# NSA and MoBA heads of a two-model kernel: probabilities turned three steps behind their scores, and the output projection begun among the last pairs

**Trace summary.** How to read it: one execution, slowest core, us unless ns; L and a number is a source line. 1 busy time by engine, 2 the same in 40 slices (tenths; PEclk the granted TensorE clock), 3 DMA queues, 4 the chain that set the end, 5 groups by cost and what they waited for, 6 DMA issues and landing times.

```text
span 2772.4 us, 42926 instructions
## 1 busy us (share of the span) xinstructions
PE 2667.0 (96%) x17035; PEld 2362.0 (85%) x17035; DVE 1944.3 (70%) x3518; ACT 1336.7 (48%) x2155; POOL 317.7 (11%) x191
## 2 busy tenths in 40 slices
PE   7999999999999999999999999999999899899997
PEld 7889999998888889799999988888787678786776
DVE  4667988975555654769988855556666769656588
ACT  4434544444545533435554445555335457453475
POOL 0005940000000001139600000000011000000000
PEclk9999999999999999999999999999999999999999
DMA  6354554455555644335544555656541469522486
GB/s 221 93 198 125 176 168 159 160 162 181 193 194 192 220 164 155 122 128 179 175 155 158 160 180 193 194 194 201 182 145 25 151 225 355 172 84 88 164 300 236
DMA packets 175415, 480.04 MB, mean 173 GB/s; under 512 B 27232, under 2 KB 43504, under 8 KB 175216
## 3 DMA queue, kind: packets, MB, share of 16 engines
q1 hardware_dynamic: 172048, 474.34, 51.6%
q10 hardware_dynamic: 3168, 2.97, 0.4%
HBM read 475.67 MB, written 1.57 MB: 172 GB/s over the span
## 4 chain that ended last, share of the span: by engine, by line
PE 81%; issue 9%; DVE 5%; POOL 2%; ACT 2%; DMA 0%; ACTq 0%; POOLq 0%; SPq 0%; DVEq 0%
PE ps L135 80%; POOL ring_rest L155 2%; PE ps L138 1%; DVE big L163 1%; DVE spl L155 1%; ACT big L141 1%; DVE st L183 1%; ACT whi L141 1%; DVE xb L163 0%; POOL big L155 0%; ACT spl L141 0%; DVE big L155 0%; ACT xr L141 0%; DVE xr L155 0%; DMA ring<-in_w_mem_kv_dram 0%
## 5 line engine op out<-in xcount | busy, mean ns | idle before, releaser
L141 ACT ACTIVATE whi<-ring 128x1024 fp32r<-128x1024 f32 x512 | 542.5, 1060 | 687.1 <-PE ps L135 686.8
L135 PE MATMUL ps<-xr,whi 128*128 128x256 f32 x4096 | 749.5, 285 | 11.2 <-POOL ring_rest L155 10.7
L155 DVE TENSOR_TENSOR ring_rest<-ring,whi 128x1024 fp32r<-128x1024 f32 x412 | 503.7, 1223 | 319.5 <-ACT whi L141 319.5
L135 PEld LDWEIGHTS ps<-xr,whi 128*128 128x128 f32 x4096 | 639.5, 192 | 14.1 <-DVE big L189 8.6
L135 PE MATMUL ps<-whi,Ar 128*128 128x512 f32 x2048 | 631.9, 390 | 4.5 <-DVE Ar L155 4.5
L135 PE MATMUL ps<-xr,ring_rest 128*128 128x256 f32 x2048 | 580.1, 283 | 0.0
L155 DVE TENSOR_TENSOR spl<-ring,spl 128x1024 fp32r<-128x1024 f32 (+3 forms) x384 | 435.5, 1163 | 102.8 <-ACT spl L141 92.7
L135 PEld LDWEIGHTS ps<-whi,Ar 128*128 128x128 f32 x2048 | 385.1, 188 | 84.9 <-DVE Ar L155 4.9
L141 ACT ACTIVATE spl<-ring 128x1024 fp32r<-128x1024 f32 (+3 forms) x384 | 373.2, 1008 | 87.5 <-PE ps L135 76.2
L135 PE MATMUL ps<-ring_rest,Ar 128*128 128x512 f32 x1024 | 399.1, 390 | 0.0
L135 PEld LDWEIGHTS ps<-xr,ring_rest 128*128 128x128 f32 x2048 | 393.7, 192 | 0.0
(11 more groups left out here) (135 smaller groups left out, 2338.1 us busy)
## 6 DMA issues: line engine op xcount, KB each, us to landing
ring<-in_peer_u_dram SPq DMA_DIRECT2D x256, 512.0 KB, 3.5
ring<-in_peer_v_dram SPq DMA_DIRECT2D x256, 512.0 KB, 3.6
ring<-in_moe_gate_up_dram SPq DMA_DIRECT2D x128, 512.0 KB, 5.0
ring<-in_moe_w_down_dram SPq DMA_DIRECT2D x64, 512.0 KB, 5.1
ring<-in_peer_w_q_dram SPq DMA_DIRECT2D x32, 512.0 KB, 5.1
ring<-in_sb_w_in_dram SPq DMA_DIRECT2D x24, 512.0 KB, 4.5
ring<-in_ab_w_in_dram SPq DMA_DIRECT2D x20, 512.0 KB, 6.0
ring<-in_w_out_dram SPq DMA_DIRECT2D x16, 512.0 KB, 4.7
```

Of the source, the lines that this page charges most:

```text
L135: return self.e.matmul(o, l, r, start=start, stop=stop)
L141: return self.e.activation(o, i, f, **k)
L155: return self.e.tensor_tensor(o, a, b, op)
```

**Timings so far.**

| | us |
|---|---|
| median of 3 runs (2773.86, 2774.64, 2785.14) | 2774.64 |
| the profiled execution's own time | 2774.07 |
| its span, first to last instruction | 2772.4 |
| TensorE matmuls busy | 2667.0 |
| TensorE weight loads busy | 2362.0 |
| VectorE busy | 1944.3 |
| ScalarE busy | 1336.7 |
| POOL busy | 317.7 |
| DMA, mean over the span | 173 GB/s |
| mean granted TensorE clock | 0.987 |

**Task.**

```python
def nsa_moba_mixer(x, positions, w_in, w_out, ...):
    proj = x @ w_in
    qa, kc, vc, ksl, vsl, kw, vw, ga, qm, km, vm = jnp.split(proj, EVEN_SPLITS, axis=-1)
    ...
    o_a = nsa_attention(...)        # gates[0]*compressed + gates[1]*selected + gates[2]*window
    o_b = moba_attention(...)
    return jnp.concatenate([o_a, o_b], axis=-1) @ w_out

x = layer_norm(DEEPNORM_ALPHA * x + mix, ln_mix_g[layer], ln_mix_b[layer])
```

**Change tried.**

- `pair_pe`, `pair_dve` and `pair_act`: transposes and copy of a pair come three steps behind its scores, not two; out four, not three; store five, not four; the factor two, not one.
- Scores use banks 0 to 3, turned probabilities 6 and 7. A fourth buffer for probabilities (`pair_p`), eight places for the row statistics.
- `busy` is called in steps 0, 1 and 2 only.
- The pair loops end at step 22. A new function `nsa_finish` runs the steps that are left, and among them turns the quarters and projects.
- The first output weights are split among the pairs: rounding behind ScalarE's steps 0 and 1, rests behind VectorE's steps 2 and 3.
- No barrier and no fillers between pairs and projection.

```diff
--- before.py
+++ after.py
@@ -859,6 +859,8 @@
                 return
             if stage == "gla":
                 gla_finish(e, name, following)
+            elif stage == "nsa":
+                nsa_finish(e, name, following)
             elif stage == "stick":
                 stick_finish(e, name, following)
             else:
@@ -2149,7 +2151,7 @@
         KEYS = ((0, 128), (128, 384))
 
         def score_bank(i):
-            return (0, 1, 6, 7)[i % 4]
+            return i % 4
 
         def copied(i):
             return vec if i % 3 == 0 else acted
@@ -2158,7 +2160,8 @@
             return scr[:, 10928 + 384 * (i % 3):11312 + 384 * (i % 3)]
 
         def pair_p(i):
-            return scr[:, 12080 + 384 * (i % 3):12464 + 384 * (i % 3)]
+            a = (12080, 12464, 12848, 7344)[i % 4]
+            return scr[:, a:a + 384]
 
         def pair_pt(i):
             return scr[:, 15066 + 384 * (i % 2):15450 + 384 * (i % 2)]
@@ -2167,7 +2170,7 @@
             return scr[:, 6832 + 128 * (i % 4):6960 + 128 * (i % 4)].rearrange("p (t e) -> p t e", t=2)
 
         def pair_stat(i, a):
-            return st[:, 8 * (i % 4) + 2 * a:8 * (i % 4) + 2 * a + 2]
+            return st[:, 8 * (i % 8) + 2 * a:8 * (i % 8) + 2 * a + 2]
 
         def pair_pe(pe, s):
             if s < NP and s % 2 == 0:
@@ -2182,16 +2185,16 @@
                             ins.then_inc(*psum.next(("pair_scores", i)))
                 for i in (s, s + 1):
                     give(pe, score_bank(i), (vec, ("pair_max", i)))
-            i = s - 2
+            i = s - 3
             if 0 <= i < NP:
-                b = 2 + i % 2
+                b = 6 + i % 2
                 take(pe, b)
                 pe.wait_ge(*acted.at(("pair_exp", i)))
                 for k in range(3):
                     ins = tp(pe, bank(b)[:, 128 * k:128 * k + 128], pair_p(i)[:, 128 * k:128 * k + 128])
                 ins.then_inc(*psum.next(("pair_turned", i)))
                 give(pe, b, (copied(i), ("pair_copied", i)))
-            i = s - 3
+            i = s - 4
             if 0 <= i < NP:
                 j, b, PT = pairs[i], 4 + i % 2, pair_pt(i)
                 take(pe, b)
@@ -2203,7 +2206,7 @@
                 give(pe, b, (vec, ("pair_stored", i)))
 
         def pair_dve(dve, s):
-            i = s - 4
+            i = s - 5
             if 0 <= i < NP:
                 j, f = pairs[i], pair_stat(i, 2)
                 held = mix[:, :, j["col"]:j["col"] + 64] if j["gate"] is None else pair_held(i)
@@ -2223,7 +2226,7 @@
                     d = slice(*KEYS[t])
                     dve.add_min(pair_s(i)[:, d], bank(b)[:, d], (C("causal"), caus1)[t], -0.125,
                                 pair_stat(i, 0)[:, t:t + 1]).then_inc(*vec.next(("pair_max", i, t), ("pair_max", i)))
-            i = s - 1
+            i = s - 2
             if 0 <= i < NP:
                 j = pairs[i]
                 dve.wait_ge(*acted.at(("pair_exp", i)))
@@ -2231,29 +2234,29 @@
                 if j["gate"] is not None:
                     dve.wait_ge(*vec.at(("pair_factor", i)))
                     dve.tensor_tensor(pair_stat(i, 2), pair_stat(i, 2), j["gate"], ALU.mult).then_inc(*vec.next(("pair_factor", i)))
-            i = s - 2
+            i = s - 3
             if 0 <= i < NP and copied(i) is vec:
                 dve.wait_ge(*psum.at(("pair_turned", i)))
                 if i >= 2:
                     dve.wait_ge(*psum.at(("pair_out", i - 2)))
-                dve.tensor_copy(pair_pt(i), bank(2 + i % 2)[:, 0:384]).then_inc(*vec.next(("pair_copied", i)))
+                dve.tensor_copy(pair_pt(i), bank(6 + i % 2)[:, 0:384]).then_inc(*vec.next(("pair_copied", i)))
 
         def pair_act(act, s):
             i = s - 1
             if 0 <= i < NP:
-                if i >= 3:
-                    act.wait_ge(*psum.at(("pair_turned", i - 3)))
+                if i >= 4:
+                    act.wait_ge(*psum.at(("pair_turned", i - 4)))
                 for t in range(2):
                     d = slice(*KEYS[t])
                     act.wait_ge(*vec.at(("pair_max", i, t)))
                     act.activation(pair_p(i)[:, d], pair_s(i)[:, d], ACT.Exp, bias=pair_stat(i, 0)[:, t:t + 1], scale=-1.0,
                                    accum_out=pair_stat(i, 1)[:, t:t + 1]).then_inc(*acted.next(("pair_exp", i)))
-            i = s - 2
+            i = s - 3
             if 0 <= i < NP and copied(i) is acted:
                 act.wait_ge(*psum.at(("pair_turned", i)))
                 if i >= 2:
                     act.wait_ge(*psum.at(("pair_out", i - 2)))
-                act.activation(pair_pt(i), bank(2 + i % 2)[:, 0:384], ACT.Copy).then_inc(*acted.next(("pair_copied", i)))
+                act.activation(pair_pt(i), bank(6 + i % 2)[:, 0:384], ACT.Copy).then_inc(*acted.next(("pair_copied", i)))
 
         def pair_pool(pool):
             for t in range(2):
@@ -2272,12 +2275,12 @@
             psum.close(("end", "N"))
             busy(pe, 4)
             join(pe, "N")
-            for s in range(NP + 3):
+            for s in range(NP - 1):
                 if s == 1:
                     cmp_out_pe(pe)
-                busy(pe, 3 if s < 3 else 0)
+                if s < 3:
+                    busy(pe, 3)
                 pair_pe(pe, s)
-            psum.close(("end", "nsa"))
 
         def nsa_act(act):
             act.wait_ge(*vec.at(("x4", "x", 3, 1)))
@@ -2285,20 +2288,22 @@
             project_all(act, projN, "x4", 2, HOOKS_N["A"])
             acted.close(("end", "N"))
             join(act, "N")
-            for s in range(NP + 3):
+            for s in range(NP - 1):
                 pair_act(act, s)
-            acted.close(("end", "nsa"))
+                if s < 2:
+                    round_half(act, ("wo2", 0), s)
 
         def nsa_dve(dve):
             project_all(dve, projN, "x4", 2, HOOKS_N["V"])
             vec.close(("end", "N"))
             join(dve, "N")
             dve.wait_ge(arrival("causal1"), 16)
-            for s in range(NP + 4):
+            for s in range(NP - 1):
                 pair_dve(dve, s)
                 if s == 1:
                     cmp_store_dve(dve)
-            vec.close(("end", "nsa"))
+                if s in (2, 3):
+                    rest_half(dve, ("wo2", 0), s - 2)
 
         def nsa_pool(pool):
             for name in "abcde":
@@ -2316,7 +2321,55 @@
             gps.close(("end", "N"))
             join(pool, "N")
             pair_pool(pool)
-            gps.close(("end", "nsa"))
+
+        def nsa_finish(e, name, following):
+            marks = ([(gps, ("pair_added", 15))], [(gps, ("pair_added", 15))],
+                     [(vec, ("pair_stored", i)) for i in range(16, 20)], [(vec, ("pair_stored", i)) for i in range(20, 24)])
+
+            def turn_rows(k):
+                out_turn(e, name, k, marks[k], (1, 3, 6, 7)[k])
+            if e.name == "P":
+                pair_pe(e, NP - 1)
+                turn_rows(0)
+                pair_pe(e, NP)
+                turn_rows(1)
+                pair_pe(e, NP + 1)
+                out_half(e, name, 0, 0, following)
+                pair_pe(e, NP + 2)
+                out_half(e, name, 0, 1, following)
+                pair_pe(e, NP + 3)
+                turn_rows(2)
+                out_both(e, name, 1, following)
+                turn_rows(3)
+            elif e.name == "A":
+                pair_act(e, NP - 1)
+                pair_act(e, NP)
+                turn_rows(0)
+                pair_act(e, NP + 1)
+                turn_rows(1)
+                out_half(e, name, 0, 0, following)
+                pair_act(e, NP + 2)
+                out_half(e, name, 0, 1, following)
+                turn_rows(2)
+                out_both(e, name, 1, following)
+                turn_rows(3)
+            elif e.name == "V":
+                pair_dve(e, NP - 1)
+                pair_dve(e, NP)
+                pair_dve(e, NP + 1)
+                turn_rows(0)
+                turn_rows(1)
+                out_half(e, name, 0, 0, following)
+                pair_dve(e, NP + 2)
+                out_half(e, name, 0, 1, following)
+                pair_dve(e, NP + 3)
+                turn_rows(2)
+                pair_dve(e, NP + 4)
+                out_both(e, name, 1, following)
+                turn_rows(3)
+            if e.name in "PAV":
+                for k in range(2, 4):
+                    out_both(e, name, k, following)
 
 
 
```

**After the run.** About level: a run takes 0.28% less time than it did.

| | before | changed |
|---|---|---|
| median of 20 runs each, us | 2778.47 (2773.86 to 2786.2) | 2771.79 (2767.37 to 2773.7) |
| profiled execution, its own time | 2774.07 | 2767.39 |
| its span | 2772.4 | 2765.7 |
| first scores to end of the projection | 71.69 (2073.07 to 2144.76) | 68.81 (2074.08 to 2142.89) |
| mean granted clock, profiled execution | 0.987 | 0.988 |

The ratio of the times is 0.9972, with a 95% interval of 0.9963 to 0.9981: 5 to 10 us less, 7.8 in the middle. Within one kernel the times follow the granted clock: of the changed kernel's 20 runs, the fastest (2767.37 us) had a mean of 0.987 and the slowest (2773.7) 0.984.

A forecast was written before the change was run, and what follows sets the result against it. TensorE was taken to bound the pair stage, idling 6.6 us there, mostly in six waits at bank 7. Terms -7.4 + 0.8 + 2.2 - 1.9 = -6.3 us gave 2767.8 us profiled, 2768.4 against the median; range 2762 to 2777.

The forecast's parts named there:

- gate removed: Pair stage: busy no longer takes bank 7 in later steps, so six TensorE waits go; -7.4 us, at least 6.4.
- third step, copies: Pair stage: later transposes give nothing by themselves; VectorE copies of odd pairs 3, 9, 15, 21 come late; +0.8 us.
- barrier and fillers removed: Between pairs and projection: 0.3 us of late copy and 1.6 us go if the new tail stays covered; -1.9 us.
- early rests: Head of pair stage: VectorE's two rests delay the first out matmuls and pair 2's copy; +2.2 us, bounds 0 and 4.5.
- clock: Pair stage, rival 3: TensorE's clock falls behind the new wait for out 0; 2785 to 2800 us if throughout; 6%.
- tight place: Ahead of the projection: VectorE's rest of quarter 0 is ready just before TensorE wants it, margin 0.1 to 0.2 us.
- Rival 1: Pair stage packs to its weight loads, 1.37 us a pair and not 1.45; 2766 us; 8%.
- Rival 2: Pair stage: the bank 7 wait hides another just behind, so half of the 7.4 us comes back; 2772 us; 17%.
- Rival 4: The clock's fall at 2185 shifts: avoided, 2763 us; one more elsewhere, 2773 us; 5% each.
- Rival 5: Projection's first half finds quarter 0 late and the tail opens again, -1.9 becomes 0; 2770 us.

The follow-up runs named there:

- run 1: The kernel before with only the gate removed, busy called in steps 0 to 2 only; stretch 65.89 us, ratio 0.9967.
- run 2: The changed three-step pair stage, with the barrier, fillers and late first weight unit of before; stretch 65.45 us, ratio 0.9968.
- run 9: The changed kernel with first weights rounded ahead of ScalarE's step 0, rests ahead of VectorE's step 0 and behind step 1; stretch 63.32 us, ratio 0.9946.
- run 5: The changed kernel once more, unedited, against the kernel before; stretch 64.70 us, ratio 0.9957.
- run 7: The kernel before with only the early split of the first output weights added among the pairs; stretch 74.05 us, ratio 0.9999.
- run 8: The changed kernel with rests behind VectorE's steps 10 and 16, and the taking of every fourth pair's bank put back; stretch 69.51 us, ratio 0.999.

**Why the prediction came out as it did.**

| term | forecast, us | measured, us | from |
|---|---|---|---|
| gate removed | -7.4 | -5.8 | run 1 |
| third step, copies | +0.8 | -0.4 | run 2 less run 1 |
| barrier and fillers removed | -1.9 | -2.1 | run 9 less run 2 |
| early rests | +2.2 | +1.4 | run 5 less run 9 |
| sum | -6.3 | -7.0 | run 5 less before, clock at 1.00 in both |
| clock | 0 | 0 or +4.1 | run 5, profile after |

The measured terms are differences of runs that lead from the kernel before to the change, so they add up to the total by construction, and each holds for the order in which the parts were added: in the old order the early rests alone cost 0.8 (run 7), in the new one 1.4. The gate was priced a second time, in the new order, at 5.6 (run 8).

**Bound and gate: right.** The six waits were bank 7's, from `busy(pe, 0)`. Put back into the new order they return, five of them in the 23 steps of its loop (run 8).

**Size of the gate: 1.6 us too much.** I argued from the steady pace and took each wait as pure loss. 5.8 is even less than my lower bound of 6.4, the waits alone, as other work was late right behind them: the copy of pair 0 on VectorE (0.9 us from start to start in run 1), that of pair 12 (0.3) and that of pair 21 (0.5). I put the lateness of pair 0's copy down to the rests. It was there without them.

**Third step: the sign was wrong.** "Gives nothing by itself" and "+0.8 for odd copies" was the step that failed; my bounds for it were 0 and 1.4. Without the gate the two-step order does wait, 0.95 us in two places (run 1), and the three-step order 0.57 in one (run 2). Of the four odd copies pair 3's and pair 9's cost the 0.3 us that pair 6's cost before: in run 9 the matmuls that read pair 3's copy start at 2088.66, 0.64 behind the transposes ahead of them and not 0.34. In the first profile the slow clock hides that. For pair 15 it was 0.08, for 21 nothing in the change. I had multiplied one row by four, and against it I had set only the 0.3 us which even copies cost while the gate still hid most of what they would cost without it.

**Rests: right in kind, 0.8 too much.** The gap of 1.7 us stood where and as long as forecast (1.9), but 0.6 of it is the copy's own (run 2) and not the rests'. The further 0.3 that I expected of pair 2's copy on ScalarE did not come: the matmuls that read it start 0.39 us behind the transposes ahead of them, as elsewhere (2088.02 to 2088.41 in run 5). The 0.39 us wait of run 5 is for pair 3's copy on VectorE.

**Tail: right, with its tight place.** 2.1 us against 1.9. Margin 0.2 us against 0.1 to 0.2 forecast, 3.70 us to the first projection matmul against 3.9, 28.2 to its end against 28.3. From there to the experts' weights, issued at 2164.81, it is 21.9 us as in the earlier trace rows.

**Clock: missed, at 6%.** I gave its fall 6% and tied it to the new gap. It did fall in the profiled execution, for 10 us and 4.1 us of loss. It then stayed away behind the same gap in run 5. What decides it in a given execution stays open; the runs exclude only that a gap of 1.7 or even 2.7 us always brings it. Two marks that I had set as proof against me were met: a clock under 1.00 before 2140, and a pace over 3.1 us (5.22 at half clock, 3.20 at pair 9's copy). The projection ended 1.9 us earlier than before and not 6 to 7. The number still came out, as the parts that were not changed took less time in that execution.

**The other rivals.** Rival 1, the stage packing to its weight loads: the fastest pace in any run was still 2.90 us for two pairs, so no. At that pace, with no wait in the way, weight loads are busy some 84% of the time (4.20 of 5 us in run 5, 2090 to 2095). The measure that the Trainium skill gives in "Perfetto Trace Analysis", section "Identifying the Most-Contended Engine", put the stage's headroom at 14 us; of the 8.5 us found in the whole stretch some 6.4 lie in the stage, and no run found more. Rival 2, the gate as cover: true for 1.6 us of 7.4. Rival 4, falls that shift: both halves of it came in the first profile. The fall behind the router lasted some 7 us and not 10, three later ones did not come, and one more came in the pair stage. Rival 5 did not come.

**What to carry to other kernels.**

Look for the resource that a wait is really on: the six waits named a VectorE result that no waiting instruction reads, and a helper called with a count of zero was the cause; one line gave 5.8 of 7.0 us. A wait taken away shows what stood behind it, so price it by the next thing late and not by its own length; and put filler work for an in-order engine where that engine waits, ahead of nothing that another engine needs (run 9: 1.4 us for moving the same two instructions). Where an effect is under 0.3% of the time, compare the stretch, with the clock of the stretch beside it, and add up terms there.

**What the runs showed of the hardware.**

The fall of TensorE's clock was less tied to a gap than I had thought: 10 us at 0.50 behind a wait of 1.71 us in one execution, 1.00 throughout behind 1.72 us in another of the same program, 1.00 behind 2.68 us in another kernel, and 0.66 over 5 us in that one where the pace was the usual one. The price is clear where it came: two pairs in 5.22 us and not 2.90, 4.1 us in all, and 1.6 us for the short fall in run 7. VectorE's minimum took 0.28 and 0.42 us at either clock, so it was not slowed. 10 us at half clock cost 4.1 and not 5; about 0.5 of the difference is the lateness of pair 3's copy, which delays TensorE in run 5 and is covered in the slow execution.
